# Memory rows stored from the weights' queue, modulation rows taken and turned one unit earlier

**Profiler page.** The page is one execution under the profiler, slowest core; times in us unless marked ns, Lnnn a source line. Parts: engine busy times, 40 slices in busy tenths (PEclk is TensorE's granted clock), DMA queues, the critical chain, the costliest instruction groups (busy, mean ns, idle before and its releaser), DMA issues. The chain is left out here.

```text
span 3642.8 us, 53291 instructions
## 1 busy us (share of the span) xinstructions
PE 3444.2 (95%) x21996; PEld 2815.5 (77%) x21996; DVE 1715.0 (47%) x2813; ACT 1480.7 (41%) x2296; POOL 323.5 (9%) x342
## 2 busy tenths in 40 slices
PE   7989999999978889889699999999999999999998
PEld 5878888888867878768377777887777777788787
DVE  7665564565525655544744444334235444443332
ACT  6564343344324343232365555322226555632211
POOL 0000230130003223100200000000100000000000
PEclk8999999999988999889799999999999999999999
DMA  9642332233440010066322222333432222233342
GB/s 373 211 131 62 91 106 73 86 98 105 124 156 22 30 48 26 14 221 217 132 87 82 79 80 83 107 98 104 137 113 79 76 81 80 80 99 98 98 139 81
DMA packets 148544, 383.39 MB, mean 105 GB/s; under 512 B 14256, under 2 KB 37040, under 8 KB 148304
## 3 DMA queue, kind: packets, MB, share of 16 engines
q1 hardware_dynamic: 136208, 336.34, 29.3%
q0 software_dynamic: 12096, 43.66, 3.5%
HBM read 350.38 MB, written 29.56 MB: 104 GB/s over the span
## 5 line engine op out<-in xcount | busy, mean ns | idle before, releaser
L2482 PE MATMUL lay_acc<-lay_u_hi,lay_whi 128*128 128x512 f32 x2240 | 897.9, 401 | 0.0
L2482 PE MATMUL lay_acc<-lay_u_hi,lay_wlo 128*128 128x512 f32 x2240 | 874.1, 390 | 0.0
L2482 PE MATMUL lay_acc<-lay_u_lo,lay_whi 128*128 128x512 f32 x2240 | 873.2, 390 | 0.0
L2778 DVE TENSOR_TENSOR lay_wlo<-lay_stage,lay_whi 128x1024 fp32r<-128x1024 f32 x288 | 360.9, 1255 | 525.0 <-ACT lay_whi L2619 524.4
L2482 PEld LDWEIGHTS lay_acc<-lay_u_hi,lay_whi 128*128 128x128 f32 x2240 | 421.5, 188 | 106.8 <-issue 21.9
L2619 ACT ACTIVATE lay_whi<-lay_stage 128x1024 fp32r<-128x1024 f32 x288 | 302.9, 1054 | 473.5 <-PE lay_acc L2482 417.0
L2482 PEld LDWEIGHTS lay_acc<-lay_u_lo,lay_whi 128*128 128x128 f32 x2240 | 421.6, 188 | 90.7 <-issue 6.7
L2482 PEld LDWEIGHTS lay_acc<-lay_u_hi,lay_wlo 128*128 128x128 f32 x2240 | 420.9, 188 | 90.0
L846 PE MATMUL proj_lat<-proj_u_hi,proj_whi 128*128 128x512 f32 x832 | 340.3, 409 | 12.4 <-DVE proj_wlo L1062 12.4
L846 PE MATMUL proj_lat<-proj_u_hi,proj_wlo 128*128 128x512 f32 x832 | 327.8, 394 | 0.0
L1062 DVE TENSOR_TENSOR proj_wlo<-tokens_unit_stage,proj_whi 128x512 fp32r<-128x512 f32 x212 | 154.2, 730 | 367.9 <-ACT proj_whi L956 367.7
(11 more groups left out here) (414 smaller groups left out, 5478.9 us busy)
## 6 DMA issues: line engine op xcount, KB each, us to landing
lay_stage<-units_dram SPq DMA_DIRECT2D x288, 512.0 KB, 3.5
tokens_unit_stage<-in_units_dram SPq DMA_DIRECT2D x212, 256.0 KB, 2.7
front_stage<-in_w_ada_dram SPq DMA_DIRECT2D x64, 512.0 KB, 5.3
front_stage<-in_w_kv_dram SPq DMA_DIRECT2D x32, 512.0 KB, 4.5
out_stage<-in_w_out_dram SPq DMA_DIRECT2D x16, 1024.0 KB, 5.5
out_wg<-in_w_ada_dram POOLq DMA_DIRECT2D x32, 512.0 KB, 4.8
tokens_x_sb<-scr_arow SPq DMA_DIRECT2D x32, 256.0 KB, 4.3
tokens_x_sb<-in_xT_dram SPq DMA_DIRECT2D x4, 1536.0 KB, 9.8
```

The lines of the kernel that those rows point to most:

```text
L2482: mm = pe.matmul(bank_of(t)[:], w[:, i % SLOTS, k, :], u[:, kt, :], start=(kt == n == 0), stop=(kt == KT - 1 and n == 2))
L2778: dve.tensor_tensor(wlo[:, i % SLOTS, :, :], stage[:, i % DEEP, :, :], whi[:, i % SLOTS, :, :].bitcast(F32), ALU.subtract)\
```

**Old kernel.**

| what | value |
| --- | --- |
| time, median of 3 runs | 3642.96 us (3642.27 to 3644.92) |
| the profiled execution | 3644.64 us, its span 3642.8 us |
| TensorE busy in the span | 3444.2 us (95%) |
| VectorE, ScalarE busy | 1715.0 us (47%), 1480.7 us (41%) |
| GpSimd busy | 323.5 us (9%) |
| first stage, last TensorE work | ends at about 227.1 us |
| next stage, first TensorE work | starts at 239.41 us |

**Task.**

```python
mod_lat = c_act @ w_ada[l] + b_ada[l]          # shift, scale (gate later), width 2048 each
mod_ctx = cc_act @ w_ada[l] + b_ada[l]
u_l = rms_norm(h_lat, pre_w) * (1 + scale_l[:, None]) + shift_l[:, None]
...
mn = rmsnorm(mem, mem_norm_g[l])               # for l in 0, 1
mkv = mn @ w_mem_kv[l]                         # 256 x 1024, keys and values of the memory
```

**Change tried.** The four stores of memory rows (two DMA of 256 KB each) are issued by SyncE instead of GpSimd. SyncE issues those of block r behind its load of the unit that is 6 (DEEP) after the unit at which VectorE copies block r; the last block's stores come behind all loads. The taking of a modulation block's rows by VectorE moves from three units to two behind its last unit, and the turning by TensorE from six to five.

```diff
--- before.py
+++ after.py
@@ -184,8 +184,8 @@
     xsq_at = {XSQ_AT + 2 * k: k for k in range(KT)}
     XVAR_AT = XSQ_AT + 2 * KT
     scale_at = {XVAR_AT + 6 + k: k for k in range(KT)}
-    rows_at = {last_of["a", b] + 6: b for b in range(NB) if last_of["a", b] + 6 < NU}
-    take_at = {last_of["a", b] + 3: b for b in range(NB) if last_of["a", b] + 3 < NU}
+    rows_at = {last_of["a", b] + 5: b for b in range(NB) if last_of["a", b] + 5 < NU}
+    take_at = {last_of["a", b] + 2: b for b in range(NB) if last_of["a", b] + 2 < NU}
     kv_at = {last_of["k", r] + 3: r for r in range(NK) if last_of["k", r] + 3 < NU}
 
     with Phase(nc, "front") as ph:
@@ -219,6 +219,13 @@
         with nc.Block() as block:
             @block.sync
             def _(sp):
+                def store_kv(r):
+                    for j in range(2):
+                        sp.wait_ge(kv_taken, 2 * r + j + 1)
+                        row = r % 2 * 512 + j * 256
+                        sp.dma_start(dr.mkvT[r // 2][row:row + 256, :].rearrange("(m p) t -> p m t", p=P),
+                                     obuf[:, j, :].rearrange("p (m t) -> p m t", m=2)).then_inc(kv_stored[j], 16)
+
                 sp.dma_start(cact[:], dr.cT).then_inc(c_loaded, 16)
                 for i, (kind, b, u) in enumerate(seq):
                     if i >= DEEP:
@@ -234,21 +241,10 @@
                     if i in x_load_at:
                         g = x_load_at[i]
                         sp.dma_start(x_sb[:, 4 * g:4 * g + 4, :], dr.xT.rearrange("(k p) t -> p k t", p=P)[:, 4 * g:4 * g + 4, :]).then_inc(x_loaded[g], 16)
+                    if i - DEEP in kv_at and kv_at[i - DEEP] < NK - 1:
+                        store_kv(kv_at[i - DEEP])
                 for i, (t, h) in enumerate(unit_order()[:W_DEEP]):
                     sp.dma_start(unit_stage[:, i, :, :].rearrange("p k n -> p (k n)"), dr.in_units[t, h]).then_inc(unit_loaded[i], 16)
-
-            @block.gpsimd
-            def _(pool):
-                def store_kv(r):
-                    for j in range(2):
-                        pool.wait_ge(kv_taken, 2 * r + j + 1)
-                        row = r % 2 * 512 + j * 256
-                        pool.dma_start(dr.mkvT[r // 2][row:row + 256, :].rearrange("(m p) t -> p m t", p=P),
-                                       obuf[:, j, :].rearrange("p (m t) -> p m t", m=2)).then_inc(kv_stored[j], 16)
-
-                for i, (kind, b, u) in enumerate(seq):
-                    if kind == "k" and u == 2 and b >= 1:
-                        store_kv(b - 1)
                 store_kv(NK - 1)
 
             @block.tensor
```

**Outcome.** The edit hardly moved the run time (-0.2%).

| kernel | median, us | runs | lowest to highest |
| --- | --- | --- | --- |
| before | 3642.28 | 10 | 3636.9 to 3646.19 |
| changed | 3634.23 | 10 | 3632.91 to 3640.69 |

The ratio is 0.998, with a 95% interval of 0.9971 to 0.999: the changed kernel is 8.05 us faster by these medians, and by 3.6 to 10.6 us by the interval (0.001 and 0.0029 of 3642 us). The profiled execution has a span of 3632.8 us (before 3642.8 us). Note at once how wide the runs of one kernel lie: 9.3 us for the kernel before.

A forecast was written before the change was run, and what follows sets the result against it. Up to about 227 us TensorE and VectorE were taken to bound the stretch in turn. The handover's gain was worked out as 2.1 us, the sum written as 3642.96 - 2.2, about 3640.7 us, range 3637.5 to 3643.2.

The forecast's parts named there:

- The place: Only the handover from the first stage to the next surely lies on the path; inside the stage no gain expected.
- The turn: At the handover, TensorE's last turn comes one unit earlier, VectorE's three operations run under the products, copies end near 228.4 us.
- The barrier as a fixed 3.36 us: Between GpSimd's last store issue (230.70 us) and the next stage's first VectorE operation (234.06 us), taken as unchanged.
- SyncE's issues: SyncE's two store issues at the handover, estimated at 0.1 to 0.3 us, ending near 228.6 us.
- GpSimd's descriptor work inside the stage, up to 1 us: GpSimd's 1.45 us of store work, three times in the stage, may have slowed VectorE; up to 1 us more gain.
- Stores holding up the weights' loads, 3653 us: Strongest way to slower: in the shared queue stores delay loads three times by about 4 us; slower by over 0.2%: chance 0.02.
- The range: Whole kernel: 3637.5 to 3643.2 us around 3640.7 us, with chance 0.93 of staying within 0.2%.

**Why the prediction was right and wrong.**

The main cause of the shorter time: in the kernel before, GpSimd's last two stores kept all engines from the next stage. Its issues ended at 230.70 us, its closing drain (the last instruction of its part of the stage, ahead of the barrier) ran until 233.10 us, and the next stage started at 234.06 us. With SyncE issuing the stores, the last drain is 0.12 us long. From the start of VectorE's last copies to the next stage it took 5.80 us before and 2.80 us after; with the stores alone moved 2.78 us, with the turns alone moved 5.81 us. So the stores give 3.0 us and the earlier turn 1.3 us, 4.26 us together. The timed difference was 8.05 us in the first series and 3.34 us when it was repeated.

- **The place: right.** The prediction said that only the handover behind the first stage surely lies on the path. It moved by 4.26 us, and inside the stage TensorE's 5.0 us of waits for the memory copies and its busy time from 160 to 200 us stayed the same.
- **The turn: right.** VectorE's three operations were to go under TensorE's last products and the copies to end near 228.4 us. They ended at 228.29 us.
- **The barrier as a fixed 3.36 us: wrong, the step that failed.** The prediction took all the time between GpSimd's last issue and the next stage as a barrier that stays. Only 1.10 us stayed (SyncE's second issue ended at 228.70 us, the next stage began at 229.80 us). The other 2.26 us were GpSimd's drain, which ended 0.37 us behind the landing of the second store (232.73 us), and went with the stores. So the 2.1 us that it worked out for the handover should have been 4.3 us. It named 3 us as possible, if the issues released the barrier later than their records show, but left that out of the sum. What would have told it is the view of the line that ends the block, which lists each engine's drain. The timeline leaves drains out, and the wait that it shows before VectorE's first operation of the next stage names the sequencer of TensorE, which had drained by 227.1 us.
- **SyncE's issues: too low.** They were put at 0.1 to 0.3 us, which no row gave. They measured 0.38 us each; the first ran beside the second copy, and the second ended 0.41 us behind the copies, where 0.2 us was expected.
- **GpSimd's descriptor work inside the stage, up to 1 us: no sign of it.** With the first three blocks' stores left on GpSimd and the last on SyncE, the next stage started at 229.54 us, against 229.80 us with all on SyncE. The sum had taken 2.2 us where its terms give 2.1 us; the tenth between them stands for nothing that was measured.
- **Stores holding up the weights' loads, 3653 us: did not happen.** From 118 us on, where the stores fall, the two kinds of weight load landed after 4.7 and 4.4 us (medians) in both kernels, and no engine waited for one in either.
- **The range: too narrow for its base.** It rested on a median of three runs, 3642.96 us. The kernel before had medians of 3642.28, 3640.41 and 3639.39 us in three series, and single runs from 3635.8 to 3647.3 us. Even a sum with the right 4.3 us gives 3638.7 us, not the measured 3634.23 us. A repeated timing of the changed kernel gave 3636.05 us. Over all runs the means differ by 5.2 us, about 3.9 to 6.4 us, and on the one chip of the two later series by 4.3 us (54 and 11 runs, standard error 0.9 us): the handover's 4.26 us lie inside both. What the first 8.05 us had beyond it is mostly scatter, as it did not come back. In the two profiles the lead went from 4.3 to 13.7 and back to 10.1 us in code that is the same. Two of its steps (2.3 us more, 1.6 us less) were seen to fall where one execution has a stretch at 1.2 GHz and the other has not. Two executions whose next stage started at 234.06 and 234.07 us, the kernel before and the changed one with its handover made 3.8 us longer, took 3408.7 and 3404.7 us from there to the end. Whether 1 or 2 us beyond the handover still belong to the change, by where it puts the later stages against the clock's falls, stays open: the median of that lengthened kernel was 2.1 us under before's, with an interval from 4.7 us less to 1.8 us more.

The Trainium skill, page "Perfetto Trace Analysis", section "DMA Instruction — SWDGE (GPSIMD)", says that the recorded end of a DMA issued by GpSimd is the end of descriptor generation and not that of the data's movement. The trace agrees: the two issues were recorded as 0.73 us each, and the data had landed 2.6 and 2.8 us after their starts. By that rule the end of the second record, at 230.70 us, was no sign that the store was done.

**What to carry to other kernels.**

Where a stage ends in a barrier, look at each engine's drain at the block's end, not only at its last recorded operation. Here the stores that GpSimd issued last held everybody until they had landed, and the same stores issued by SyncE did not; that is safe only where whoever reads the data later waits for the stores' semaphores. It was enough to move the last two transfers; the earlier ones drained unseen. And before a range of a few microseconds is given, see how far repeated medians of the unchanged kernel lie apart: here 2.9 us.

**What the runs showed of the hardware.**

In three profiles GpSimd's drain ended just behind the landing of its last DMA. In the kernel before the second store landed at 232.73 us and the drain ended at 233.10 us; with the turns alone moved these were 231.50 and 231.87 us; with only the last stores on SyncE, where GpSimd's own last ones met the loads' traffic, 208.63 and 208.93 us. The drain was 3.28, 3.28 and 7.47 us long, but ended 0.37, 0.37 and 0.30 us behind the landing. The landings of that last case (KB each, median us from issue to landing, issues at 200.88 and 201.61 us):

```profile
scr_mkvT<-tokens_kv_out POOLq DMA_DIRECT2D x2, 256.0 KB, 6.5
```

SyncE's drain did not wait: in the changed kernel it was over at 228.88 us, and the second store landed at 230.64 us. The data are safe there because a later stage of the kernel waits for the stores' semaphores.

The granted clock behind the same code is not the same in each execution. At one place of the projection stage, near 850 us, TensorE has a short gap. In the kernel before it sat idle there for 2.4 us, and the clock then fell to 1.2 GHz for a few microseconds. In the changed kernel it was idle for 1.6 us and nothing fell. The length of the gap alone does not decide it: in the repeated changed kernel 1.7 us idle were followed by a fall (first two lines below), and with only the last stores on SyncE 2.0 us were not (last two).

```profile
840.00:845.00 5.00, 3.88 (x18) 2.87 (x16) 4.85 (x13) 3.15 (x5) 0.00 (x0) 1.00 0.00 0
845.00:850.00 5.00, 4.40 (x16) 3.83 (x17) 2.35 (x5) 3.52 (x10) 0.00 (x0) 0.66 0.47 165
...
840.00:845.00 5.00, 3.02 (x17) 2.31 (x17) 4.93 (x14) 4.04 (x8) 0.00 (x0) 1.00 0.00 0
845.00:850.00 5.00, 5.00 (x25) 4.15 (x24) 2.10 (x4) 2.78 (x7) 0.00 (x0) 1.00 0.79 239
```

What else decides it was not found.
